# Private buffers for scratch that shared other tensors, and 32-row short products, in a two-layer decoder step

### What is the reference?

```python
def nsa_block(q, pos, gates, kw_span, vw_span, kw_pos, k_cmp, v_cmp, ks_blk, vs_blk, cmp_end, cmp_to_slc):
    s_c = jnp.einsum('btghd,bngd->btghn', qf, k_cmp.astype(F32)) * scale
    p_c = masked_softmax(s_c, (cmp_end[None, None, :] <= t)[:, :, None, None, :])
    o_c = jnp.einsum('btghn,bngd->btghd', p_c, v_cmp.astype(F32))
...
    o_s = jnp.einsum('btghk,bgtkd->btghd', p_s, v_s)
...
    o_w = jnp.einsum('btghs,bsgd->btghd', p_w, vw_span.astype(F32))
...
    o = g[..., 0:1] * o_c + g[..., 1:2] * o_s + g[..., 2:3] * o_w
```

### What does the change do?

Four buffers that lay inside tensors of other uses (`rows`, one slot of the probability ring, `shortT`, `hidT`) get memory of their own. `v_cmp_p` shrinks from four copies side by side, zero outside the own 32 rows, to one matrix that holds the values in each of its four 32-row strips. The short product then reads only the strip of its head, of both operands: 32 rows and not 128.

```diff
@@ stage_attend
-        rows = c.x_sum[:, 0:2 * P].rearrange("p (g n) -> p g n", g=2)
+        rows = sb("rows", [P, 2, P])
@@ stage_attend_prompt
-        prob_own = sb("prob", [P, n_prob - 3, SEQ])
-        prob = [prob_own[:, i, :] for i in range(n_prob - 3)] + [x[:, 0:SEQ] for x in (c.x_sum, c.sq_sum, c.shift)]
+        prob_own = sb("prob", [P, n_prob - 2, SEQ])
+        prob = [prob_own[:, i, :] for i in range(n_prob - 2)] + [c.sq_sum[:, 0:SEQ], c.shift[:, 0:SEQ]]
...
-            shortT = c.k("cos")[:, 0:4 * P].rearrange("p (n k q) -> p n k q", n=2, k=2)
+            shortT = sb("shortT", [P, 2, 2, P])
...
-                        n, chunk, lhsT = t.short
-                        products = [(lhsT, shortT[:, n % 2, chunk, :])] + products
+                        n, chunk, part, lhsT = t.short
+                        products = [(lhsT, shortT[part, n % 2, chunk, :])] + products
@@ prompt_tiles
-                            t.short = (n_short, side, short[1](a, side, i))
+                            t.short = (n_short, side, slice(32 * i, 32 * i + 32), short[1](a, side, i))
@@ stage_compress
-        hidT = c.sq_sum[:, 0:N]
+        hidT = sb("cp_hidT", [P, N])
...
-                pool.memset(v_cmp_p[:, :, :], 0.0).then_inc(v_clear, 1)
+                pool.memset(v_cmp_p[:, :], 0.0).then_inc(v_clear, 1)
                 fetch(pool, 1)
...
-                    dve.tensor_copy(v_cmp_p[32 * i:32 * i + NCMP_P, i, :], c.ps[0:NCMP_P, 2, 0:2 * P])
+                    dve.tensor_copy(v_cmp_p[32 * i:32 * i + NCMP_P, :], c.ps[0:NCMP_P, 2, 0:2 * P])
@@ program
-            v_cmp_p = sb("v_cmp_p", [P, 4, 2 * P])
+            v_cmp_p = sb("v_cmp_p", [P, 2 * P])
...
-                (short, lambda a, s, i: v_cmp_p[:, i, a * P + s * HD:a * P + (s + 1) * HD])),
+                (short, lambda a, s, i: v_cmp_p[32 * i:32 * i + 32, a * P + s * HD:a * P + (s + 1) * HD])),
```

### What did one profiled run look like?

One profiled execution on the slowest core, in us unless ns is written; L12 is line 12 of the kernel. 1 busy time (PEld: TensorE's weight loads), 2 busy tenths in 40 slices (PEclk: granted clock), 3 DMA queues, 4 the chain that ended last, 5 costly groups with the idle time before them and its releaser, 6 DMA issues. The chain is left out here.

```text
span 1830.3 us, 31487 instructions
## 1 busy us (share of the span) xinstructions
PE 1649.3 (90%) x12463; PEld 1520.9 (83%) x12465; DVE 772.0 (42%) x1473; ACT 649.3 (35%) x1282; POOL 294.0 (16%) x362
## 2 busy tenths in 40 slices
PE   7997188989999989989975799998798999998997
PEld 6996056989999989979965577776597999998996
DVE  3414973453323323355426564443445333332334
ACT  3523353342222212245417465554324222222222
POOL 1001720510000002210033233332051000000210
PEclk9999598989999999989987899999798999999997
DMA  5331201222332332313342111000321232323221
GB/s 149 82 93 47 52 1 50 71 66 84 88 90 82 91 89 81 84 26 90 93 131 72 47 59 80 2 1 28 103 79 55 83 92 82 90 80 95 83 76 49
DMA packets 253291, 132.43 MB, mean 72 GB/s; under 512 B 45142, under 2 KB 252106, under 8 KB 253002
## 3 DMA queue, kind: packets, MB, share of 16 engines
q1 hardware_dynamic: 251402, 127.39, 24.4%
q0 software_dynamic: 1792, 3.76, 0.7%
HBM read 124.81 MB, written 10.43 MB: 74 GB/s over the span
## 5 line engine op out<-in xcount | busy, mean ns | idle before, releaser
L227 PE MATMUL ps<-x_hi,w_hi 128*128 128x272 f32 x2224 | 465.0, 290 | 10.5 <-DVE w_lo L242 5.9
L231 PE MATMUL ps<-x_hi,w_lo 128*128 128x272 f32 x2224 | 462.8, 290 | 0.0
L229 PE MATMUL ps<-x_lo,w_hi 128*128 128x272 f32 x2224 | 461.2, 289 | 0.0
L237 ACT ACTIVATE w_hi<-w_raw 128x1024 fp32r<-128x1024 f32 (+1 forms) x179 | 199.6, 1115 | 578.9 <-PE ps L231 573.5
L244 DVE TENSOR_TENSOR w_lo<-w_raw,w_hi 128x1024 fp32r<-128x1024 f32 (+1 forms) x167 | 223.5, 1339 | 392.0 <-ACT w_hi L237 392.0
L227 PEld LDWEIGHTS ps<-x_hi,w_hi 128*128 128x128 f32 x2224 | 352.5, 190 | 12.7 <-DVEq L736 5.1
L229 PEld LDWEIGHTS ps<-x_lo,w_hi 128*128 128x128 f32 x2224 | 352.4, 190 | 0.0
L231 PEld LDWEIGHTS ps<-x_hi,w_lo 128*128 128x128 f32 x2224 | 349.8, 190 | 0.0
L227 PE MATMUL ps<-h_hi,w_hi 128*128 128x272 f32 x704 | 147.4, 291 | 9.6 <-DVEq L952 9.6
L231 PE MATMUL ps<-h_hi,w_lo 128*128 128x272 f32 x704 | 146.7, 290 | 0.0
L229 PE MATMUL ps<-h_lo,w_hi 128*128 128x272 f32 x704 | 146.1, 289 | 0.0
(11 more groups left out here) (451 smaller groups left out, 2361.3 us busy)
## 6 DMA issues: line engine op xcount, KB each, us to landing
w_raw<-in_ffn_w_gate SPq DMA_DIRECT2D x44, 512.0 KB, 3.7
w_raw<-in_ffn_w_up SPq DMA_DIRECT2D x44, 512.0 KB, 3.7
w_raw<-in_ffn_w_down SPq DMA_DIRECT2D x32, 704.0 KB, 4.5
w_raw<-in_ab_w_in SPq DMA_DIRECT2D x17, 512.0 KB, 3.9
w_raw<-in_c_w_in SPq DMA_DIRECT2D x13, 512.0 KB, 3.6
w_raw<-in_c_w_in SPq DMA_DIRECT2D x16, 256.0 KB, 3.3
w_raw<-in_c_w_out SPq DMA_DIRECT2D x32, 128.0 KB, 2.8
w_raw<-in_ab_w_in SPq DMA_DIRECT2D x10, 256.0 KB, 5.1
```

The source lines that it names most:

```text
L227: pe.matmul(out, c.w_hi[:, slot, k, :], x_hi[:, k0 + k, cols], start=first, stop=False)
L229: pe.matmul(out, c.w_hi[:, slot, k, :], x_lo[:, k0 + k, cols], start=False, stop=False)
L231: last = pe.matmul(out, c.w_lo[:, slot, k, :], x_hi[:, k0 + k, cols], start=False, stop=end)
L237: return act.activation(c.w_hi[:, slot, 0:kt, :], c.w_raw[:, slot, 0:kt, :], ACT.Copy, scale=scale)
```

### How long did it take before?

| | |
|---|---|
| time, median of 3 | 1833.84 us (1831.94 to 1840.0) |
| profiled execution: time, span | 1831.94 us, 1830.3 us |
| mean granted TensorE clock | 0.935 |
| busy: TensorE, VectorE, ScalarE, GpSimd | 90%, 42%, 35%, 16% |
| value products of the second layer's prompt attention | 1038.5 to 1265.9 us of the span |
| short products in it (tile `v_cmp_p`) | 128 matmul records, median 323 ns |

### What happened to the run time?

The kernel now needs 0.9% more time.

| | before | after |
|---|---|---|
| median, us | 1832.38 (6 runs, 1831.46 to 1840.0) | 1848.56 (6 runs, 1845.27 to 1856.54) |
| profiled execution: time, span, us | 1831.94, 1830.3 | 1844.46, 1842.6 |
| mean granted TensorE clock | 0.935 | 0.932 |
| second layer's prompt attention, first short product to last value product, us | 1038.5 to 1265.9: 227.4 | 1040.6 to 1279.3: 238.7 |

The change made the kernel slower: ratio 1.009, 95% interval 1.0068 to 1.0111, or +16 us between these medians. Of the 12.3 us between the two profiled spans, 11.3 us lie in the prompt attention of the second layer.

What follows compares the result with a forecast made beforehand. TensorE was taken to set the pace in the second layer's prompt attention. The sum was 1833.8 + 5.3 (changes of shape) - 0.5 (shorter memset) = 1838.6 us, range 1832 to 1845.

Steps and rivals of the forecast that it cites:

- TensorE bounds the stage, and what is added to its queue is paid in full: Second layer's prompt attention: TensorE busy 25.00 of 25.00 us at clock 1.00, other engines have slack, additions paid in full.
- The moved buffers cost nothing: Private `rows`, `shortT`, `hidT` and ring slot priced at nothing: six ring slots remain, other sizes and waits unchanged.
- The narrow product itself gets no shorter: Short product, first-branch tiles: stationary operand shrinks from 128*64 to 32*64, but 128 streamed columns keep its length.
- Each tile gains one change of shape at 0.09 us, 5.3 us in all: Short to value products, 64 tiles: one more shape change each at about 0.09 us, +5.8 us, partly hidden, so +5.3 us.
- The clock stays as it is: Second layer's prompt attention: granted TensorE clock read as 1.00; the sum contains no term for a clock change.
- The shorter memset gives 0.5 us back: `v_cmp_p` memset (0.95 us) shrinks to a quarter, GpSimd's page loads start up to 0.7 us sooner: -0.5 us.
- The strongest way to the other side, a narrow product that costs no extra step: Only one 32-row strip is waited for; with the shorter memset, 1833 us, no slower than before; no separate chance given.

### Why was the prediction wrong?

The prediction said 1838.6 us, within half a per cent; the kernel took 1848.56 us against 1832.38 us, 0.9% slower by the ratio, beyond the upper bound of 1845 us. The main cause of the loss is the short product, the value product of the compressed branch, on 32 rows instead of 128. With that product alone put into the old kernel it took 1850.63 us (ratio 1.009), and with the wide product put back into the changed one 1833.3 us (ratio 0.9999). It costs in two ways. It adds one change of the array's shape to each of 64 tiles, about 9 us, and it lowers the clock granted to TensorE while TensorE sets the pace, which is most of the rest. Two steps of the prediction failed: the price of a change of shape was too small, 0.09 us instead of 0.15 us, and the clock was taken as unchanged. The first alone would have kept the time inside the range (1833.8 + 9.6 - 0.5 = 1842.9 us); the second took it out.

- *TensorE bounds the stage, and what is added to its queue is paid in full.* Right. From 1110 to 1135 us it was busy for 25.00 of 25.00 us in both kernels, and issuing the wide short product twice, 128 passes of 0.11 us or 14 us, cost 12.7 us.
- *The moved buffers cost nothing.* Right: ratio 0.9999 (0.9988 to 1.0009) with all of them moved, so no cost shows beyond about 2 us.
- *The narrow product itself gets no shorter.* Right: two passes span 0.43 us, with 128 rows as with 32, at the same 128 streamed columns.
- *Each tile gains one change of shape at 0.09 us, 5.3 us in all.* Right in kind, too small in size. A change cost 1.59 - 1.44 = 0.15 us in a tile of three key blocks, which is 9.6 us over 64 tiles. I had taken only the step from the last pass of the old shape to the first of the new one (0.20 instead of 0.11 us). The second pass behind the change comes late as well. In the kernel before, the two short passes behind the transposes spanned 0.43 us, so they started 0.43 - 0.27 = 0.16 us apart, and passes in the run of one shape 0.11 us. That row was among those that I read. The weight loads show the same break: within one shape a load begins 0.10 us ahead of its matmul, and behind a change it does not, after 0.17 us of idle. They had 62 more such waits after the change. That the missing early load is what delays the matmuls is the likely reading; no run separates the two. Two controls bear the size out. With the narrow product set between two value products, which is one more change in 48 tiles, a tile took another 0.13 us. With the wide product cut into two by columns, which is a change of shape without narrow rows, a tile took 1.57 us, and the kernel 8.5 us more than before. The Trainium skill, TensorEngine Tiling (Array Packing), Key Properties, says that changing the tiling mode, not just the tile, drains the TensorE. The trace agrees in so far as each of these changes costs 0.15 us; whether the array runs empty cannot be told from it, as the records of the old and the new shape still overlap (the last short pass ends, by its modelled end, at 1102.88 us, the first value pass starts at 1102.81).
- *The clock stays as it is.* This was not said but assumed, as the sum had no term for it, and it is where the range failed. From 1060 to 1085 us the granted clock was 0.83 after and 1.00 before. The narrow rows do that. With 128 added passes of 32 rows the mean clock over 1040 to 1280 us was 0.87 instead of 0.97, and they cost 36 us for 13 us of passes. With 128 added passes of 128 rows it was 0.99, against 0.98 before, and they cost 12.7 us. The cut by columns, with the same pauses as the changed kernel, ran at 0.99. Over the stage the clock stood at its lower level for 0.2 to 7.7 us in the four profiles with wide short products, and for 14.4 to 58.5 us in the four with narrow ones. The cut by columns took 8.5 us more than before where the change took 16 us, so some 6 to 8 us of the change belong to the clock. This remainder is less firm than the rest: the ratios, 1.0053 (1.0034 to 1.0071) and 1.009 (1.0068 to 1.0111), overlap at their edges. In the two profiled executions the share is smaller: the lower level lasted 14.4 us after and 7.7 us before, and at half speed the added 6.7 us lose at most 3.4 us of the 11.3 us in the stage. That execution, at 1844.46 us, was the fastest of the changed kernel. The executions of the changed kernel show how its time goes with the clock: 1845.27 us at a mean clock of 0.934, and in a later one 1859.99 us at 0.922.
- *The clock does not follow the busy share.* TensorE was busy for 25.00 of 25.00 us in that stretch at clock 0.83, and for 24.72 of them at 1.00 before. The Trainium skill, TensorE: Matmul & The Clock Gate, What's actually happening, says that the gate is set by how busy the engine has been; taken as the profile's busy time, the trace does not agree, and the measurement decides.
- *The shorter memset gives 0.5 us back.* Wrong, and small. It fell from 0.952 to 0.311 us, but GpSimd's first page load started 1.19 us behind its start in both kernels (966.68 to 967.87, and 968.94 to 970.13), so the loads did not follow the memset any sooner.
- *The strongest way to the other side, a narrow product that costs no extra step.* It did not come: from the short product to the value products the changed kernel takes 0.36 us at full clock, not 0.27.

What stays open: why 32-row passes keep the clock down at all, and how much a pause adds once they are there. All 14 falls of the clock inside this stage, in eight profiled kernels, began during or shortly behind a run of 16 score passes that stream only 32 columns. With wide short products there were 3 falls in four kernels, with narrow ones 11, and the clock stayed low for longer. So the narrow products seem to act together with these runs; no run took the runs out. Setting the narrow product between value products should have cost 6.2 us by its steps and cost 11 to 13 us; that the rest is clock was not shown by itself. The profiled execution of the kernel with the narrow product alone took 1858.93 us, with a clock of 0.50 from 1035 to 1060 us and the lower level for 39.5 us of the stage (it was low since before the stage and rose only at 1079.4 us), where its other three took 1846.63 to 1850.7 us. The instructions of the stage are those of the changed kernel, so the size of the loss by the clock varies between executions.

### What carries over to other kernels?

On a TensorE that is full, using fewer rows of the array made a product no cheaper here: its two passes took 0.43 us with 32 rows as with 128. If the shape then differs from its neighbours', zeroes in the unused rows are the faster choice. Several small products of one shape that stand together would share one change of shape; that was not tried. When pricing a change of shape, count from the last instruction ahead of it to the second one behind it and read the granted clock by stretch, since a kernel can lose time there with its busy share at 100%.

### What did the runs show of the hardware that was not expected?

- Matmul passes on 32 of 128 rows lowered the granted clock of a TensorE that the profile shows as fully busy: mean 0.87 over 1040 to 1280 us in a stage with 256 such passes, 0.99 with 256 passes of all rows in their place. In those kernels TensorE was busy without a gap before the clock fell. The falls came at the runs of passes that stream 32 columns (14 of 14).
- A change of shape costs two late passes, not one: 0.20 us to the first and 0.16 us to the second instead of 0.11 us each, the same for a change of rows (128*64 and 32*64) and of columns (128*64 and 128*32).
